# Twenty-four V rows on TensorE inside the spreading, x1 loaded in pieces, and the last norms reordered and shared among engines

**Trace summary.** The page is one execution under the profiler, slowest core; times in us unless marked ns, Lnnn a source line. Parts: engine busy times, 40 slices in busy tenths (PEclk is TensorE's granted clock), DMA queues, the critical chain, the costliest instruction groups (busy, mean ns, idle before and its releaser), DMA issues.

```text
span 1525.6 us, 16229 instructions
## 1 busy us (share of the span) xinstructions
PE 1392.8 (91%) x5291; PEld 934.9 (61%) x5291; DVE 1175.4 (77%) x2275; ACT 272.4 (18%) x639; POOL 681.9 (45%) x578
## 2 busy tenths in 40 slices
PE   2999999989999999999999936878999996999992
PEld 2487867745568888888888835654444442444440
DVE  4653637587899999999999879997776766676678
ACT  1421111011111212121212115772000000000001
POOL 1006003236665555554545663203756564656650
PEclk8899999989999999999999977999999998999996
DMA  9956016479999999999999995305999999999992
GB/s 348 408 210 221 20 50 207 139 250 371 370 328 383 348 383 383 367 396 377 378 386 373 398 374 160 99 29 212 408 409 409 409 406 406 402 409 405 397 400 114
DMA packets 143081, 478.30 MB, mean 314 GB/s; under 512 B 15083, under 2 KB 35093, under 8 KB 138901
## 3 DMA queue, kind: packets, MB, share of 16 engines
q0 software_dynamic: 75648, 274.24, 47.5%
q1 hardware_dynamic: 63494, 198.85, 34.0%
q10 hardware_dynamic: 3856, 4.19, 0.8%
HBM read 468.83 MB, written 8.39 MB: 313 GB/s over the span
## 4 chain that ended last, share of the span: by engine, by line
DVE 41%; DMA 23%; PE 19%; issue 8%; DVEq 6%; POOL 4%; ACT 0%; POOLq 0%
DMA rings<-in_peer_v,idx 21%; DVE yf L1163 11%; PE pa L1359 8%; DVE rings L1139 6%; POOL rings L535 3%; DVEq L1094 3%; PE pb L1484 3%; DVE temps L1195 2%; DVE hT L1198 2%; DVE big L1210 2%; PE pb L1359 1%; DVE temps L1063 1%; DVE temps L1066 1%; DVE temps L1104 1%; DMA rings<-in_peer_u,idx 1%
## 5 line engine op out<-in xcount | busy, mean ns | idle before, releaser
L535 POOL DMA_INDIRECT rings<-in_peer_v,idx x256 | 303.3, 1185 | 408.8 <-DVE yf L1163 312.1
L535 POOL DMA_INDIRECT rings<-in_peer_u,idx x256 | 308.0, 1203 | 275.4 <-DVE temps L1139 112.9
L1139 DVE CUSTOM_DVE_ANT_0 rings<-rings,h2f 128x1024 f32<-128x1024 f32 x256 | 320.5, 1256 | 78.6 <-DMA rings<-in_peer_u,idx 77.8
L1163 DVE SCALAR_TENSOR_TENSOR yf<-rings,temps,yf 128x1024 f32<-128x1024 f32 x238 | 307.5, 1292 | 88.3 <-DMA rings<-in_peer_v,idx 84.8
L1676 PE MATMUL pa<-rings,big 128*128 128x512 f32 x256 | 122.3, 601 | 13.9 <-DMA rings<-in_peer_v 13.1
L1359 PE MATMUL pa<-hT,big 128*128 128x256 f32 (+2 forms) x528 | 131.7, 405 | 0.0
L1676 PE MATMUL pb<-rings,big 128*128 128x512 f32 x256 | 120.7, 594 | 0.0
L1676 PE MATMUL pa<-hT,big 128*128 128x512 f32 x256 | 120.3, 592 | 0.0
L1676 PE MATMUL pb<-hT,big 128*128 128x512 f32 x256 | 120.3, 593 | 0.0
L1359 PEld LDWEIGHTS pa<-hT,big 128*128 128x128 f32 (+1 forms) x528 | 98.0, 188 | 29.8 <-issue 17.3
L1631 PE MATMUL pa<-hT,rings 128*128 128x256 f32 x512 | 113.1, 379 | 0.0
(11 more groups left out here) (226 smaller groups left out, 1605.0 us busy)
## 6 DMA issues: line engine op xcount, KB each, us to landing
rings<-in_peer_ut SPq DMA_DIRECT2D x64, 512.0 KB, 6.8
hT<-in_peer_ut SPq DMA_DIRECT2D x64, 512.0 KB, 6.8
rings<-in_peer_v SPq DMA_DIRECT2D x64, 512.0 KB, 6.8
hT<-in_peer_v SPq DMA_DIRECT2D x64, 512.0 KB, 6.7
big<-in_w_mod SPq DMA_DIRECT2D x24, 1024.0 KB, 10.6
big<-in_w_in SPq DMA_DIRECT2D x16, 1024.0 KB, 6.8
big<-in_wq_tiles SPq DMA_DIRECT2D x8, 1024.0 KB, 8.2
big<-in_w_out SPq DMA_DIRECT2D x1, 4096.0 KB, 16.7
```

What stands on the lines that cost most here:

```text
L535: pool.indirect_dma_start(ring, None, table[:, :], bass.IndirectOffsetOnAxis(ap=idx_col, axis=0)).then_inc(landed, 16)
L1139: nc.vector.tensor_tensor_reduce(out=u, in0=u, in1=h2f[:, n % 2, :], scale=1.0, scalar=0.0, op0=ALU.mult, op1=ALU.add, accum_out=dots[:, n ...
L1163: nc.vector.scalar_tensor_tensor(out=y, in0=v, scalar=coef, in1=y, op0=ALU.mult, op1=ALU.add).then_inc(s_vu, 1)
```

**Starting point.**

| | us |
|---|---|
| median of 3 runs (lowest to highest) | 1530.61 (1528.69 to 1533.42) |
| profiled execution, its own time | 1527.3 |
| profiled execution, span | 1525.6 |
| TensorE, VectorE, GpSimd, ScalarE busy | 1392.8, 1175.4, 681.9, 272.4 |
| spreading on VectorE, first operation to last (timeline) | 923.5 to 1041.5 |
| window 890 to 900: TensorE busy, VectorE busy, GB/s | 2.01, 7.70, 411 |
| window 900 to 1000: TensorE, VectorE, ScalarE busy, GB/s | 67.35, 97.92, 57.69, 153 |
| window 1225 to 1300: TensorE busy, granted clock, GB/s | 61.89, 0.91, 406 |
| window 1300 to 1400: TensorE busy, VectorE busy, GB/s | 100.00, 69.21, 405 |
| window 1480 to 1500: TensorE busy, VectorE busy, GB/s | 16.76, 16.36, 272 |

**Task.**

```python
def _peer(h, ...):                 # 8 heads, 128 x 128 keys, top 16 experts per head and token
    ...
    a = gelu(einsum('thkd,td->thk', peer_u[ib], tb))     # dot of each chosen U row with its token
    return einsum('thk,thkd->td', gate * a, peer_v[ib]) # weighted sum of the chosen V rows

x2 = _layernorm(alpha * x1 + (1.0 + gate2) * y, ln2_g, ln2_b)
```

**Change tried.**

- `BY_TENSOR` grows by eight rows in front: rows 120 to 143 are summed by TensorE inside the spreading, rows 120 to 127 into `pb` (block 1), rows 128 to 143 into `pa` (block 0); VectorE adds both results to `yf`. The half rows are spread evenly over the 64 steps.
- x1 (2 MB) and the three rows of parameters (0.5 MB each) are loaded in seven pieces, one behind every fourth chunk of V, and no longer all behind chunk 64.
- The last norms have a buffer for each block, and the order of blocks 0, 2, 3, 1. VectorE does the norm of block 0, waits for TensorE's dense sums, does blocks 2 and 3, and only then takes up the last sixteen gathered rows: eight of them itself, the last eight on TensorE into `pc`, with diagonals that ScalarE makes ahead. GpSimd does the last multiplication and addition of blocks 0, 2 and 3, behind its last gather; VectorE those of block 1.

```diff
+TAIL_T = 8
-        ln2t = [big[:, 7168:8192], big[:, 8192:9216]]
+        ln2t = [big[:, 7168 + D * i:7168 + D * (i + 1)] for i in range(NB)]
+        tail_diag = big[...].rearrange("p (s n) -> p s n", s=TAIL_T)
+        LAST_T = TOPK * NF - TAIL_T
+        ln2_order = [0, 2, 3, 1]
-        BY_TENSOR = range(SPREAD_AT - LAG, SPREAD_AT - TOPK // 2)
-        row_half_at = {2 + 3 * k + half: (row, half) for k, row in enumerate(BY_TENSOR) for half in range(2)}
+        BY_TENSOR = range(SPREAD_AT - LAG - 8, SPREAD_AT - TOPK // 2)
+        HALVES_IN = DT // 4 - 2
+        row_halves = {}
+        for k in range(2 * len(BY_TENSOR)):
+            row_halves.setdefault(1 + k * HALVES_IN // (2 * len(BY_TENSOR)), []).append((BY_TENSOR[k // 2], k % 2))
...
@@ sync: loads and stores @@
-                if i == NKEYS + 64:
-                    sp.dma_start(x1r[:, :, :], x1_d.rearrange("b p d -> p b d")).then_inc(s_tail, 16)
+                for b in range(NB):
+                    if i == NKEYS + 64 + 4 * b:
+                        sp.dma_start(x1r[:, b, :], x1_d[b]).then_inc(s_tail, 16)
+                if i == NKEYS + 80:
                     sp.dma_start(gate2r, gate2_d).then_inc(s_tail, 16)
+                if i == NKEYS + 84:
                     sp.dma_start(ln2g, ln2_g.partition_broadcast(P)).then_inc(s_tail, 16)
+                if i == NKEYS + 88:
                     sp.dma_start(ln2b, ln2_b.partition_broadcast(P)).then_inc(s_tail, 16)
...
@@ gpsimd @@
-                    pool.wait_ge(s_vu, row - RU - RV + 1)
+                    if row - RU - RV < LAST_T:
+                        pool.wait_ge(s_vu, row - RU - RV + 1)
+                    else:
+                        pool.wait_ge(s_vp, row - RU - RV - LAST_T + 1)
...
+            for p_, b in enumerate(ln2_order[:-1]):
+                pool.wait_ge(s_nm, p_ + 1)
+                for half in range(2):
+                    cols = slice(D // 2 * half, D // 2 * (half + 1))
+                    times(ln2t[p_][:, cols], ln2t[p_][:, cols], ln2g[:, cols])
+                    pool.drain()
+                    plus(x1r[:, b, cols], ln2t[p_][:, cols], ln2b[:, cols]).then_inc(s_finp, 1)
@@ scalar @@
+            act.wait_ge(s_wl, 1)
+            act.wait_ge(s_blk, NKEYS + 64)
+            for k in range(TAIL_T):
+                n, s = divmod(LAST_T + k, TOPK)
+                nc.scalar.activation(tail_diag[:, k, :], ident[:, :], ACT.Identity, bias=0.0,
+                                     scale=expof[:, n % 4, s:s + 1]).then_inc(s_dt, 1)
...
@@ vector: dense_weights @@
-                    if q == 0:
-                        weights(WITHIN)
+                    if q == 2:
+                        weights(LATE)
                         nc.vector.nop(nofuse=True).then_inc(s_w8, 1)
-                    if q == DT // 4 - 6:
-                        add_rows(WITHIN % 2, BY_TENSOR[-1] + 1)
+                    if q == DT // 4 - 20:
+                        add_rows(1 - LATE % 2, TOPK * LATE)
+                    if q == DT // 4:
+                        add_rows(LATE % 2, BY_TENSOR[-1] + 1)
@@ vector: end of the program @@
+            weights(NF - 1)
+            nc.vector.nop(nofuse=True).then_inc(s_wl, 1)
             group(NF, 0, LAG % TOPK)
-            dve.wait_ge(s_tail, 64)
+            dve.wait_ge(s_tail, 16 * (NB + 3))
             normalise2(0, yf[:, 0, :])
-            group(NF, LAG % TOPK)
-            group(NF + 1, 0, LAG % TOPK)
-            finish(0)
-            normalise2(1, yf[:, 1, :])
             dve.wait_ge(s_blk, 2 * NKEYS)
-            normalise2(2, pa[:, :])
-            finish(1)
-            normalise2(3, pb[:, :])
-            finish(2)
+            normalise2(1, pa[:, :])
+            normalise2(2, pb[:, :])
+            group(NF, LAG % TOPK, TOPK + LAG - TOPK - TAIL_T)
+            dve.wait_ge(s_vp, TAIL_T)
+            nc.vector.tensor_tensor(yf[:, 1, :], yf[:, 1, :], pc[:, :], ALU.add)
+            normalise2(3, yf[:, 1, :])
             finish(3)
@@ tensor @@
-            pe.wait_ge(s_ya, 1)
+            pe.wait_ge(s_ya, 2)
...
+            for k in range(TAIL_T):
+                v, landed, times = v_slot(LAST_T + k)
+                pe.wait_ge(s_dt, k + 1)
+                pe.wait_ge(landed, 16 * times)
+                for half in range(2):
+                    cols = slice(512 * half, 512 * (half + 1))
+                    mm = nc.tensor.matmul(pc[:, cols], tail_diag[:, k, :], v[:, cols], start=k == 0,
+                                          stop=k == TAIL_T - 1)
+                mm.then_inc(s_vp, 1)
```

More of the change, by code:

```diff
@@ L81, in build @@
         yf = sb("yf", [P, 2, D])
-        temps = sb("temps", [P, 2480])
+        temps = sb("temps", [P, 2496])
         ident = sb("ident", [P, P])
@@ L145, in small @@
             at[0] += n
-            assert at[0] <= 2480
+            assert at[0] <= 2496
             if dt is not F32:
@@ L174, in build @@
         stats = small([2, 6])
-        mvs, stds, rstds, shifts = small([2, 2]), small([2]), small([2]), small([2])
+        mvs, stds, rstds, shifts = small([4, 2]), small([4]), small([4]), small([4])
         mv, std, rstd = mvs[:, 0, :], stds[:, 0:1], rstds[:, 0:1]
@@ L186, in build @@
         gate2r, ln2g, ln2b = (big[:, 4096 + D * i:4096 + D * (i + 1)] for i in range(3))
-        ln2t = [big[:, 7168:8192], big[:, 8192:9216]]
+        ln2t = [big[:, 7168 + D * i:7168 + D * (i + 1)] for i in range(NB)]
+        tail_diag = big[:, 7168 + NB * D:7168 + NB * D + TAIL_T * P].rearrange("p (s n) -> p s n", s=TAIL_T)
         sc_d = dram("scores_d", [HEADS, NB, P, 2 * NKEYS])
@@ L276, in build @@
         s_vu = sem("v_rows_used")
+        s_wl = sem("last_weights_ready")
+        s_dt = sem("diagonal_of_last_rows_ready")
+        s_vp = sem("last_v_rows_used_by_tensor")
+        s_finp = sem("result_of_gpsimd_ready")
         s_blk = sem("expert_block_used")
@@ L337, in build @@
         SPREAD_AT = TOPK * 9 + 8
-        BY_TENSOR = range(SPREAD_AT - LAG, SPREAD_AT - TOPK // 2)
-        row_half_at = {2 + 3 * k + half: (row, half) for k, row in enumerate(BY_TENSOR) for half in range(2)}
-        WITHIN = BY_TENSOR[0] // TOPK
+        BY_TENSOR = range(SPREAD_AT - LAG - 8, SPREAD_AT - TOPK // 2)
[3 more added lines that the diff above has]
+            row_halves.setdefault(1 + k * HALVES_IN // (2 * len(BY_TENSOR)), []).append((BY_TENSOR[k // 2], k % 2))
+        first_of = [min(r for r in BY_TENSOR if r // TOPK % 2 == b) for b in range(2)]
+        last_of = [max(r for r in BY_TENSOR if r // TOPK % 2 == b) for b in range(2)]
+        LATE = BY_TENSOR[-1] // TOPK
         WT = 256
@@ L498, in _ @@
                     sp.dma_start(stream[i % RS], peer_v[e:e + NKEYS, :]).then_inc(s_s[i % RS], 16)
-                if i == NKEYS + 64:
-                    sp.dma_start(x1r[:, :, :], x1_d.rearrange("b p d -> p b d")).then_inc(s_tail, 16)
+                for b in range(NB):
+                    if i == NKEYS + 64 + 4 * b:
+                        sp.dma_start(x1r[:, b, :], x1_d[b]).then_inc(s_tail, 16)
+                if i == NKEYS + 80:
                     sp.dma_start(gate2r, gate2_d).then_inc(s_tail, 16)
+                if i == NKEYS + 84:
                     sp.dma_start(ln2g, ln2_g.partition_broadcast(P)).then_inc(s_tail, 16)
+                if i == NKEYS + 88:
                     sp.dma_start(ln2b, ln2_b.partition_broadcast(P)).then_inc(s_tail, 16)
-            for b in range(NB):
+            for p_, b in enumerate(ln2_order):
                 for half in range(2):
                     cols = slice(D // 2 * half, D // 2 * (half + 1))
-                    sp.wait_ge(s_fin, 2 * b + half + 1)
+                    if p_ < NB - 1:
+                        sp.wait_ge(s_finp, 2 * p_ + half + 1)
+                    else:
+                        sp.wait_ge(s_fin, half + 1)
                     sp.dma_start(out[0, b * P:(b + 1) * P, cols], x1r[:, b, cols]).then_inc(s_out, 16)
@@ L616, in _ @@
                 if row == SPREAD_AT + RU - 1:
-                    for v_row in range(row - LAG, BY_TENSOR[-1] + 1):
+                    for v_row in BY_TENSOR[RV:]:
                         gather_v(*divmod(v_row, TOPK))
-                elif row >= LAG and not SPREAD_AT + RU <= row <= BY_TENSOR[-1] + LAG:
+                elif row >= LAG and row - LAG not in BY_TENSOR[RV:]:
                     gather_v(*divmod(row - LAG, TOPK))
@@ L849, in _ @@
                                      scale=turned_[:, 2, t:t + 1]).then_inc(s_ga, 1)
-                if i == 3 and row_half_at.get(q + 1, (0, 1))[1] == 0:
-                    row = row_half_at[q + 1][0]
+                for row, half in row_halves.get(q + 1, []) if i == 3 else []:
+                    if half == 1:
+                        continue
+                    if row == TOPK * LATE:
+                        act.wait_ge(s_w8, 1)
                     if row == BY_TENSOR[0]:
-                        act.wait_ge(s_w8, 1)
+                        act.wait_ge(s_vu, row)
```

(39 more changed lines are left out.)

**Outcome.** Change in run time: +0.24%.

| | before | changed |
|---|---|---|
| median of 20 runs each, us (lowest to highest) | 1530.8 (1525.95 to 1536.35) | 1534.45 (1531.92 to 1539.42) |
| profiled execution, span, us | 1525.6 | 1533.6 |

The ratio changed to before is 1.0024, with a 95% interval of 1.0015 to 1.0033: the change costs about 3.7 us.

The account below looks back on a forecast made before the run. It took VectorE as the bound ahead of the spreading and saturated transfers in the dense V stage. Front -8, TensorE's stall -13 and tail +12 gave -9 us: 1522 us, range 1514 to 1530 us.

Parts of the forecast that it names:

- step 3: Dense V stage: transfers are saturated there, so the gathered rows do not gain the 13 us that TensorE gains.
- Step 1: Ahead of the spreading, VectorE bound: eight weighted rows move to TensorE, -9 us; with the second PSUM addition about -8 us.
- Step 2: Dense V stage: TensorE's 13.1 us stall behind x1 and parameter transfers goes; TensorE ends 8 + 13 us earlier, near 1476 us.
- Step 4: Tail behind TensorE's end: 41 us instead of 29, with two norms and eight gathered rows on VectorE; +12 us in the sum.
- From VectorE's eighth row to TensorE's last: Tail: the last two gathers are issued only after VectorE's eight rows; 7 us until TensorE has used row 255.
- Addition, norm, scaling, finish and store: End of the tail: addition 1.2 us, norm 5.2, ScalarE 1.1, finish 2.7, store 2.5.
- worst case: Tail and spreading: last rows held up, VectorE and GpSimd slowing each other, spreading delayed; 1535 us, chance of slower 0.07.
- The prediction's own way to a slower kernel: Norms and two extra gathers delay the last sixteen rows, VectorE and GpSimd clash, spreading delayed: 1535 us; slower 0.07.

**Why the prediction was wrong.**

The prediction was 9 us faster, 1522 us, and the kernel became 3.7 us slower (ratio 1.0024, 1.0015 to 1.0033). The main cause is that both dense norms stand in front of the last sixteen gathered rows: with that one line moved behind the eight rows of VectorE, the kernel takes 1522.0 us, ratio 0.9941, 12.7 us less than the changed one. While the norms run, all seven slots are full, GpSimd issues no gather for 16 us, and TensorE begins its last eight rows 20.2 us after its dense sums; with the line moved it begins them after 8.3 us.

By the two profiles, TensorE's dense stage ends 16.4 us earlier than before (21 forecast), and the tail behind it takes 53.2 us instead of 28.8, so 24.4 us more (12 forecast): together +8.0 us of span, where -9 was said. The tail is 12 us of the 17 us missed, the front the other 4 to 5. Of the two, the tail is the step that failed; loading x1 in pieces cost nothing of its own in the changed kernel, as step 3 shows.

**Step 1, the front: right in kind, half in size.** It said that eight weighted rows leave the stretch in which VectorE is the bound, for 8 us net. The 24 rows alone gave 4.3 us (ratio 0.9972, 0.9956 to 0.9987). Only seven of the eight rows lay in the stretch without gaps, 8.4 us. Of these some 3 us come back because the dot products, now close together, wait for U rows (1.13 and 1.81 us in that run), waits that the weighted rows had covered; and the spreading takes 119.9 us for 118.0, by the second addition and a first wait of 1 us for TensorE. Single profiles scatter here by more than the effect: with the 24 rows the spreading ends at 1037.4 to 1042.9 us in seven kernels, and at 1041.5 before.

**Step 2, TensorE's end: the stall right, the moment 4 us off.** It said that the stall of 13.1 us behind the transfers of x1 goes. No such wait is left, and TensorE ends at 1480.4 us and no longer at 1496.8; the forecast of 1476 us had in it the 8 us of step 1.

**Step 3, the gathered rows do not gain from that: too mild, they lose.** The transfers run at 400 to 410 GB/s from 1100 to 1450 us with the pieces and without, so whatever TensorE's stream of chunks takes 13 us earlier, the gathers do not get: from 1300 to 1400 us they moved 25.2 MB with the 24 rows alone and 23.3 MB with the pieces added. From the end of the spreading to the norm of block 0, which follows row 239, it takes 424.5 us before, 423.1 with the 24 rows alone and 423.8 in the changed kernel with x1 in one go, but 432.0 to 435.6 us in the five kernels that have the pieces. The prediction knew that the total was shared, but put no price on the order. In the changed kernel that costs nothing further: VectorE has block 0 normalised at 1480.2 us and waits 0.25 us more for TensorE, so the two are level there, which the prediction did not foresee. With the old tail the price shows: adding the pieces to the 24 rows took the ratio from 0.9972 to 1.0004. TensorE was through 20 us before VectorE's last row, and the ten microseconds could not be made up, as VectorE then takes 1.38 us for each row however fast they land.

**Step 4, the tail: the step that failed most.** It gave 41 us behind TensorE's end; the profile has 53.2. The norms (10.6 us) and the eight rows (11.0) were right. Two terms were not:

- *From VectorE's eighth row to TensorE's last: 7 us said, 15.45 measured.* The estimate counted from the issue of the last two gathers, and not what TensorE needs for eight rows once the first has landed. A row costs TensorE what a chunk costs it for one block, 1.72 us at the full clock, so 13.7 us for eight. It took 16.85 us, most of the difference because after 20 us without work the first 5 to 6 us ran at a granted clock of 0.50, 1.2 GHz (about 2.8 us lost); TensorE did not stand in between. The sum cannot begin before row 248 lands, its gather cannot be issued before row 241 leaves its slot, and row 241 waits behind both norms. With the norms moved behind the rows, TensorE's sum began 8.3 us after the dense stage and no longer 20.2 us, took 16.3 us, and the tail was 40.9 us. That this is the 41 us of the prediction is chance: the terms are others, as the norms lie beside TensorE's sum there.
- *Addition, norm, scaling, finish and store: 12.7 us said, 16.1 measured.* VectorE's product with gate2, its addition of x1 and the first product of the finish took 2.00, 2.12 and 1.80 us beside GpSimd's finish of the other blocks. With that work on VectorE, in its wait, they took 1.23, 1.23 and 0.69 us. The stores are not what stretched them: after GpSimd's last operation VectorE's took 0.68 to 0.69 us while the stores moved 224 GB/s. The prediction named this slowing only in its worst case. The Trainium skill, "SBUF — State Buffer", section "SBUF: two separate sides", says that VectorE and GpSimd share one pair of SBUF ports, taken for a whole instruction, which a VectorE operation with two SBUF inputs needs while GpSimd reads SBUF. The trace agrees: the addition of the PSUM tile (one input in SBUF, 1.22 us) and the batch statistics (1.28 us, one input) are not stretched.

GpSimd's own share, 14 us for three results, took 22.1 us: 4.6 us without work after its first product, about 1.26 us for each of twelve operations on half a row, but for two that were stretched to 2.06 and 2.25 us. It still ended 2.7 us before VectorE.

The prediction's own way to a slower kernel, which it priced at 1535 us with a chance of 0.07, lies next to the measured 1534.45 us. Two of its three parts are what happened (the norms hold the last rows up, and VectorE and GpSimd slow each other); the third, that the extra rows delay the spreading, did not, as these gave 4.3 us.

The order of the tail and the pieces hang together. With the norms in front VectorE waits for TensorE's dense sums, so what brings these forward counts in full: with x1 back in one go the changed kernel took 1550.9 us, ratio 1.0146, because VectorE then stood 27.3 us for them. The pieces are needed by this order of the tail and do harm in the old one. That is why three parts with their own small sums (-4.3 us for the 24 rows, +5 us for the pieces, and from there to the changed kernel, ratio 1.0004 to 1.0024, +3 us, of an uncertain size, as the two intervals overlap) end at +3.7 us.

With the last eight rows on VectorE as well, and the norms still in front, the kernel was not faster (1.0035, 1.0019 to 1.0052), though VectorE began its last norm 4.9 us earlier. By the two profiles, that norm and its finish took 15.0 us and no longer 12.0, with their operations stretched up to 2.1 us; GpSimd ended 1.1 us behind VectorE, at 1530.0 us; and as the stores leave in the order of the blocks, the last three left only behind it, and the span ended 4.2 us after the last operation and no longer 2.8. That uses up the 4.9 us.

What stayed open: no run has the 24 rows, the norms behind the eight rows and x1 in one go, so it is not shown whether the pieces help or harm once the norms are moved.

**What to carry to other kernels.**

Work that waits for another engine should not stand in front of work that frees buffers: as long as it stands, the slots are full, the transfers idle, and whoever needs the next rows starts late, here by about the length of the two norms. A stall of one stream on saturated transfers is not lost time for the others; before taking it away, ask which stream sets the end. When a job moves to another engine at the very end, price the job itself there, at the clock that it will find, and not only the arrival of its data.

**What the runs showed of the hardware.**

- VectorE operations with two inputs in SBUF grow from 1.23 us to between 1.58 and 2.14 (128x1024) and from 0.69 us to between 1.59 and 1.80 (128x512) beside GpSimd's additions and products, and these from 1.26 us to as much as 2.25. With the norms behind the eight rows, too, the same three VectorE operations took 2.14, 2.13 and 1.79 us.
- TensorE, after 20 us without work, was granted half the clock for the first 5 to 6 us of its last sum: 16.85 us for 8 rows, where 1.72 us each would be 13.7. After 8.3 us without work, with the norms moved, it again began at half the clock and took 16.34 us; with the finish on VectorE it had the full clock after 4 us and took 15.93.
- GpSimd stands 4.6 us between its first product behind the gathers and the first addition, in each of the kernels that give it this work (4.59, 4.57, 4.21 and 4.5 us):
```profile
1505.12 0.94 POOL L559 DMA_INDIRECT rings<-in_peer_v,idx  x1 [1.02 <-PE pc L1734]
1506.07 1.29 POOL L621 TENSOR_TENSOR big<-big 128x512 f32<-128x512 f32 x1
1511.95 1.27 POOL L624 TENSOR_TENSOR big<-big 128x512 f32<-128x512 f32 x1 [4.59 <-issue]
```
A drain stands between the two, and the last gather lands at about that time (5.9 us from issue in the median of these nine). That the drain waits for the gather is a reading and was not tried; the 4.6 us were not on the path that set the end.
